# One-hot batches on every second tile instead of on two tiles of three, in a two-layer decoder with product-key experts

**Profile.** The page is one execution under the profiler, slowest core; times in us unless marked ns, Lnnn a source line. Parts: engine busy times, 40 slices in busy tenths (PEclk is TensorE's granted clock), DMA queues, the critical chain, the costliest instruction groups (busy, mean ns, idle before and its releaser), DMA issues.

```text
span 4105.4 us, 50402 instructions
## 1 busy us (share of the span) xinstructions
PE 3908.1 (95%) x20142; PEld 3262.5 (79%) x20142; DVE 2316.6 (56%) x4269; ACT 1772.5 (43%) x2124; POOL 1032.6 (25%) x454
## 2 busy tenths in 40 slices
PE   6996899999999999999988898999999999999998
PEld 5885788877888888888867677887788888888886
DVE  4435478899744444444445646789994444444444
ACT  4334434445544444444443343445454444444443
POOL 1224166311122222222211114651122222222221
PEclk9998999999999999999988899999999999999999
DMA  4550445566775766666643234555777566666664
GB/s 176 186 193 26 168 175 201 183 211 210 241 237 206 251 239 233 230 241 230 240 141 130 83 135 153 194 202 187 226 218 247 212 243 234 236 239 228 237 231 168
DMA packets 279162, 823.33 MB, mean 201 GB/s; under 512 B 146064, under 2 KB 178832, under 8 KB 195216
## 3 DMA queue, kind: packets, MB, share of 16 engines
q1 hardware_dynamic: 94176, 682.73, 47.3%
q10 hardware_dynamic: 184752, 137.38, 10.6%
HBM read 750.84 MB, written 69.21 MB: 200 GB/s over the span
## 4 chain that ended last, share of the span: by engine, by line
PE 78%; DVE 17%; ACT 2%; issue 2%; POOL 1%; DMA 0%; ACTq 0%; DVEq 0%; SPq 0%; POOLq 0%
PE bank L1165 21%; PE bank L1306 12%; PE bank L1308 12%; PE bank L1304 12%; PE bank L1164 10%; DVE lo L685 4%; DVE hot1g L902 4%; DVE hot L901 3%; DVE hot1g L904 3%; PE bank L1185 3%; PE bank L1187 3%; PE bank L1186 3%; DVE stage L690 1%; ACT hi L433 1%; PE bank L1167 1%
## 5 line engine op out<-in xcount | busy, mean ns | idle before, releaser
L433 ACT ACTIVATE hi<-raw 128x1024 fp32r<-128x1024 f32 x1294 | 1362.0, 1059 | 1653.3 <-PE bank L1308 742.4
L685 DVE TENSOR_TENSOR lo<-raw,hi 128x1024 fp32r<-128x1024 f32 x887 | 1088.0, 1232 | 1513.3 <-ACT hi L433 1512.6
L1165 PE MATMUL bank<-act_t,hi 128*128 128x512 f32 x5120 | 1807.9, 400 | 53.6 <-DVE stage L690 46.6
L397 POOL TENSOR_TENSOR lo<-raw,hi 128x1024 fp32r<-128x1024 f32 x407 | 991.2, 2436 | 2998.5 <-ACT hi L433 2998.5
L1164 PE MATMUL bank<-act_t,lo 128*128 128x256 f32 x4800 | 1359.5, 283 | 0.0
L1165 PEld LDWEIGHTS bank<-act_t,hi 128*128 128x128 f32 x5120 | 951.1, 189 | 273.9 <-DVE stage L690 64.3
L1164 PEld LDWEIGHTS bank<-act_t,lo 128*128 128x128 f32 x4800 | 913.8, 190 | 13.7
L1306 PE MATMUL bank<-lo,wa 128*128 128x512 f32 x2048 | 643.2, 395 | 0.0
L1308 PE MATMUL bank<-hi,wa 128*128 128x512 f32 x2048 | 643.2, 395 | 0.0
L1304 PE MATMUL bank<-hi,wa 128*128 128x512 f32 x2048 | 643.1, 395 | 0.0
L1308 PEld LDWEIGHTS bank<-hi,wa 128*128 128x128 f32 x2048 | 383.9, 187 | 94.0
(11 more groups left out here) (209 smaller groups left out, 2290.1 us busy)
## 6 DMA issues: line engine op xcount, KB each, us to landing
raw<-in_stream SPq DMA_DIRECT2D x647, 1024.0 KB, 4.8
act_rows<-stage ACTq DMA_DIRECT2D x64, 512.0 KB, 4.6
w_rows<-w_stage ACTq DMA_DIRECT2D x64, 512.0 KB, 6.8
acts<-act_rows ACTq DMA_DIRECT2D x64, 512.0 KB, 4.0
w_part<-w_rows ACTq DMA_DIRECT2D x64, 512.0 KB, 5.4
x_res<-in_x SPq DMA_DIRECT2D x2, 1024.0 KB, 6.2
keys_sb<-in_keys ACTq DMA_DIRECT2D x2, 1024.0 KB, 4.8
out<-xn SPq DMA_DIRECT2D x2, 1024.0 KB, 4.0
```

What stands on the lines that cost most here:

```text
L397: pool.tensor_tensor(lo[:, s, :], raw[:, n0 % RAW_SLOTS, j * HALF:(j + 1) * HALF], hi[:, s, :].bitcast(F32), ALU.subtract).then_inc(lo_rea ...
L433: act.activation(hi[:, s, :], raw[:, slot, j * HALF:(j + 1) * HALF], ACT.Copy).then_inc(hi_ready[s], 1)
L685: dve.tensor_tensor(lo[:, s, :], raw[:, n0 % RAW_SLOTS, j * HALF:(j + 1) * HALF], hi[:, s, :].bitcast(F32), ALU.subtract).then_inc(lo_read ...
L1165: ins = mm(ps[:], w_hi, act_t[:, kt, :, :].rearrange("p w t -> p (w t)"), start=first, stop=last)
```

**Old kernel.**

| what | value |
|---|---|
| time, median of 3 runs | 4110.51 us (4109.59 to 4110.85) |
| the profiled execution | 4107.23 us, span 4105.4 us |
| TensorE busy | 3908.1 us, 95% |
| VectorE busy | 2316.6 us, 56% |
| ScalarE busy | 1772.5 us, 43% |
| GpSimd busy | 1032.6 us, 25% |
| granted TensorE clock | 0.976 of full speed |
| chain that ended last | TensorE 78%, VectorE 17%, ScalarE 2% |

**Reference program.**

```python
def peer_ffn(h, w_q, keys_1, keys_2, expert_u, expert_v):
    q = (h @ w_q).reshape(b, s, PEER_HEADS, 2, PEER_HALF)
    s1 = jnp.einsum('bshd,hkd->bshk', q[..., 0, :], keys_1)
    s2 = jnp.einsum('bshd,hkd->bshk', q[..., 1, :], keys_2)
    v1, i1 = lax.top_k(s1, PEER_TOPK)
    v2, i2 = lax.top_k(s2, PEER_TOPK)
    ...
    top_sc, pos = lax.top_k(cand_sc, PEER_TOPK)        # 16 experts a head, 8 heads
    ids = jnp.take_along_axis(cand_id, pos, axis=-1)   # i1 * 128 + i2
    g = jax.nn.softmax(top_sc, axis=-1)
    ...
    act = gelu(einsum('ced,cd->ce', expert_u[ids], h))
    return einsum('ce,ced->cd', g * act, expert_v[ids])
```

**Patch.** The batches go to every second tile from tile 26 on (26, 28, ... 88) instead of to two tiles of each three (26, 27, 29, 30, ... 72). The build, the copy and the stores follow the batches as before; the amount of work of every kind is the same.

```diff
 def batch_at(tile):

-    three, r = divmod(tile - BATCH_TILE, 3)
-    b = 2 * three + r
-    return b if r < 2 and 0 <= b < BATCHES else None
+    b, r = divmod(tile - BATCH_TILE, 2)
+    return b if r == 0 and 0 <= b < BATCHES else None


 def last_batch_tile(f):

-    return BATCH_TILE + 3 * (FLUSH * (f + 1) - 1) // 2
+    return BATCH_TILE + 2 * (FLUSH * (f + 1) - 1)
```

**Forecast.** The prediction took a VectorE-ScalarE loop to bound the stretch with batches: 31 pairs of about 15 us, 463 against 412 us, some 50 us a layer, about 95 us for two. It forecast 4203 us, range 4135 to 4245 us.

**Outcome.** Change in run time: +1.9%.

The changed kernel takes 4187.17 us (median of 4, 4184.83 to 4189.65), the kernel before 4110.05 us (median of 4): a ratio of 1.0189, 95% interval 1.0172 to 1.0207. The change costs 77 us.

The account below looks back on a forecast made before the run.

Parts of the forecast that it names:

- the pace is the loop's: Stretch with one-hots: a loop through VectorE and ScalarE sets the pace, TensorE waits for sums; 7.0 us a tile before.
- a pair would take about 15 us: Two tiles in the stretch after the change: sums, one-hots, hindrance, remainders, gelu, copy and split add to about 15 us.
- the 12.2 us that TensorE needs: TensorE's own time in the stretch for two tiles and one build, claimed as 12.2 us a pair.
- 463 us: Stretch of one layer after the change: 31 pairs of about 15 us were forecast to take about 463 us.
- GpSimd's hindrance of the one-hots: One-hots on VectorE last longer while GpSimd runs its own remainder; priced at 1.6 to 2.3 us a pair.
- the forecast loss of about 95 us: Both layers' stretches together: some 50 us lost a layer, about 95 us for two.
- 463 - 412 us: One layer's 62 tiles: about 463 us after the change against 322 + 16 x 5.61 = 412 us before.
- The way to the other side: In the stretch, copy and GpSimd's hits fall into slack; TensorE paces, 378 us a layer, kernel about 4042 us; faster: 0.15.

**Why the prediction was right, and where its size was off.**

The main cause: after the change, the 2.0 us copy of each built batch on ScalarE always follows the sum of the tile without one-hots, where VectorE has nothing to do but wait for ScalarE's next split. The loop VectorE - ScalarE - VectorE sets the pace of the first expert pass while batches are built, so the copy's 1.8 us are added to nearly every one of the 31 pairs of tiles in each layer. Shown by moving it: with only the copy made one tile later the changed kernel took 4076.07 us instead of 4187.17, the stretch with batches became 54 us shorter in each layer, and the pair in layer 0 fell from 14.91 to 13.09 us. And shown the other way round: with only the copy made one tile later in the kernel before, 4165.83 us instead of 4107.58.

- That TensorE waits in this stretch for VectorE's sums, and that the pace is the loop's and not an engine's load, held. VectorE's load fell (in a window of 100 us of layer 0 it was busy 79 us instead of 93), and the kernel became slower.
- That a pair would take about 15 us against the 12.2 us that TensorE needs was right for layer 0: 14.91 us in the pair read, and 461 us from the start of the first batch's one-hots to that of the last one's (761.83 to 1222.82), where 463 us were forecast. TensorE's own pace came out at 12.55 us, read in layer 1 with the copy moved, where it waited for a sum only 2.6 us in all.
- The mis-sized term is GpSimd's hindrance of the one-hots, taken at the same price in both layers. In layer 1 a pair took 14.3 us on average and the 31 pairs 443 us (2790.18 to 3233.59), 20 us less than forecast; that covers the 18 us between the forecast loss of about 95 us and the measured 77 us. The forecast's own sum, 463 - 412 us, gives 51 us a layer and 102 us for two; why it said 95 us, it doesn't tell. GpSimd's remainder hits the one-hots at another point in layer 1. The timeline of the changed kernel there, VectorE, then GpSimd (L689 is a tile's sum, L900 a one-hot, L396 GpSimd's remainder):

```profile
3012.83 0.70 DVE L689 TENSOR_REDUCE stage<-bank 128x256 f32<-128x512 f32 x1
...
3017.90 0.68 DVE L689 TENSOR_REDUCE stage<-bank 128x256 f32<-128x512 f32 x1
3018.50 1.80 DVE L900 TENSOR_SCALAR hot<-iota,i_t 128x128 f16<-128x128 f16 x1
...
3027.20 0.68 DVE L689 TENSOR_REDUCE stage<-bank 128x256 f32<-128x512 f32 x1
...
3017.75 2.50 POOL L396 TENSOR_TENSOR lo<-raw,hi 128x1024 fp32r<-128x1024 f32 x1 [11.85 <-ACT hi L432]
```

In layer 1 the tiles with a batch are those whose second half GpSimd takes, and its remainder starts while VectorE is at the sum; only 1.80 us of it fall on a one-hot that lasts 0.25 us when undisturbed, so 1.55 us are lost. In layer 0 GpSimd's half belongs to the other tiles, its remainder starts in the midst of the one-hots, and 2.1 us are lost (2.41 against 0.31). The prediction gave a span of 1.6 to 2.3 us and then took one price for both layers; layer 1 lies just below that span. Besides, it booked the copy with its 2.0 us, while the split starts 1.79 us after it.

- The way to the other side that the prediction named, with the copy in slack and TensorE setting the pace, about 4042 us, did not come with this change. Moving the copy goes about half the way there: 4076.07 us, a gain of some 31 us on the kernel before, against the 68 us of that forecast. What is missing is the hindrance in layer 0, where TensorE still waited 22.5 us for sums, and TensorE's own pace of 12.55 us a pair instead of 12.2.
- So the spacing itself is a gain of some 31 us (4076.07 us with the copy moved against 4107.58 us before the change, both with the copies beside one-hots), and the copy's place costs 111 us at that spacing (4187.17 against 4076.07 us).
- GpSimd's hindrance is in the loop too, as the prediction had it. Added up over each one-hot's time beyond 0.35 us, it cost VectorE 43 and 44 us in the two layers before and 67 and 47 us after, so 26 us more. It doesn't decide the outcome: with the copy moved it was still 66 and 46 us, and the loss was gone. With GpSimd idle there the changed kernel took 4145.33 us, 42 us less, though VectorE then had a remainder more in each pair, some 70 us in all; what taking the hindrance away without that work would give, no run shows.

**What to carry to other kernels.**

When work that is dealt out over iterations is dealt out anew, list what follows it at fixed distances on the other engines, and ask for each follower behind which wait it now stands: at a distance of four tiles, a period of three and one of two put the copy behind different sums, and 2 us of an engine that was 43% busy decided the result. A loop through two engines is priced as a sum of durations from one sum to the next, and not by busy shares. A follower that has slack belongs beside the long work of the engine that waits for it.

**What the runs showed of the hardware.**

A one-hot of VectorE that starts while GpSimd subtracts 1024 columns doesn't end before GpSimd does: the one of 911.98 lasted 2.41 us, to 914.39, beside a subtraction of 2.43 us that ended at 914.33; others of its kind last 0.31 us. In the changed kernel this held for all 57 one-hots that began while such a subtraction ran. The plain one-hots (`hot`) of layer 0, by the tile view (count, min/median/max ns, first and last start), first in the changed kernel, then in the changed kernel with GpSimd idle in the stretch:

```profile
L900 DVE TENSOR_SCALAR hot<-iota,i_t x256: 240/251/2415, 761.8 to 1229.2; 128x128 f16<-128x128 f16 x128
...
L902 DVE TENSOR_SCALAR hot<-iota,i_t x256: 236/249/261, 762.5 to 1199.2; 128x128 f16<-128x128 f16 x128
```

With GpSimd idle, none of the 256 lasted over 0.261 us; with GpSimd at work the longest took 2.415 us.

The Trainium skill, page "SBUF — State Buffer", section "Who interferes with whom", says that VectorE in a two-port mode and GpSimd exclude each other for a whole instruction, and that `tensor_scalar`, the operation of the one-hots, can enter such a mode. This case's traces agree, with 2.41 us beside 2.43 us. The section also says that the sum over a bank, `tensor_reduce`, never contends on trn2; the sum at 3017.90 lasted 0.68 us beside a subtraction from 3017.75 on, as others do.
